# Longer assumed holding times in a plan that deals out PSUM banks

**Profile.** The page is one execution under the profiler, slowest core; times in us unless marked ns, Lnnn a source line. Parts: engine busy times, 40 slices in busy tenths (PEclk is TensorE's granted clock), DMA queues, the critical chain, the costliest instruction groups (busy, mean ns, idle before and its releaser), DMA issues.

```text
span 1658.1 us, 30933 instructions; the slowest of 8 cores (1651.8 to 1658.1 us)
## 1 busy us (share of the span) xinstructions
PE 1580.5 (95%) x10249; PEld 933.2 (56%) x10249; DVE 1163.5 (70%) x1940; ACT 699.2 (42%) x1336; POOL 322.8 (19%) x246
## 2 busy tenths in 40 slices
PE   5899999999999999999989999998999999999995
PEld 4777777654444444544567676776544444445442
DVE  3688888687655656667778888886776566556677
ACT  3566666652211121124377777776522211111233
POOL 2112222100550000003412221220007300000044
PEclk9999999999999999999999999999999999999998
DMA  9960011632471123032260011107413620220022
GB/s 147 175 186 14 14 19 26 118 109 74 88 115 34 19 52 52 7 71 52 34 107 14 14 19 28 20 21 128 121 54 64 115 51 1 52 51 1 13 97 107
DMA packets 67494, 102.96 MB, mean 62 GB/s; under 512 B 20688, under 2 KB 54536, under 8 KB 61196
## 3 DMA queue, kind: packets, MB, share of 16 engines
q0 software_dynamic: 8208, 56.89, 20.6%
q1 hardware_dynamic: 59132, 44.09, 9.4%
HBM read 135.43 MB, written 17.97 MB: 93 GB/s over the span
## 4 chain that ended last, share of the span: by engine, by line
PE 82%; DVE 6%; issue 4%; ACT 3%; DMA 3%; POOL 1%; DVEq 0%; ACTq 0%; POOLq 0%; SPq 0%
PE ps L691 28%; PE ps L666 26%; PE ps L555 16%; PE ps L633 7%; PE ps L564 2%; PE ps L642 1%; DMA XTc<-XBn 1%; DMA WIN<-w_in 1%; DMA S0f<-sh 1%; DVE R L1252 1%; DVE ST L1247 1%; DVE ST L1246 0%; DVE E L1283 0%; PE ps L722 0%; ACT XBn L899 0%
## 5 line engine op out<-in xcount | busy, mean ns | idle before, releaser
L691 PE MATMUL ps<-F,HID 128*128 128x512 bf16 x2176 | 484.0, 380 | 5.1 <-DVE HID L1584 3.9
L666 PE MATMUL ps<-XT,F 128*128 128x512 bf16 (+1 forms) x2560 | 486.8, 347 | 0.0
L1193 ACT ACTIVATE SQ<-ps 128x512 f32<-128x512 f32 (+1 forms) x320 | 170.0, 533 | 696.0 <-PE ps L666 691.4
L555 PE MATMUL ps<-XTc,WIN 128*128 128x256 bf16 (+1 forms) x3264 | 370.3, 271 | 16.6 <-DMA XTc<-XBn 12.0
L1584 DVE SCALAR_TENSOR_TENSOR HID<-ps,SQ 128x512 bf16<-128x512 f32 (+2 forms) x320 | 196.6, 617 | 254.4 <-ACT SQ L1193 251.8
L666 PEld LDWEIGHTS ps<-XT,F 128*128 128x128 bf16 x2560 | 229.6, 98 | 238.1 <-issue 0.7
L691 PEld LDWEIGHTS ps<-F,HID 128*128 128x128 bf16 x2176 | 211.7, 98 | 257.4 <-issue 9.5
L555 PEld LDWEIGHTS ps<-XTc,WIN 128*128 128x128 bf16 x3264 | 309.2, 98 | 62.1 <-issue 21.2
L1556 DVE TENSOR_TENSOR R<-ps,R 128x512 f32<-128x512 f32 x408 | 276.5, 688 | 64.3 <-PE ps L691 63.5
L633 PE MATMUL ps<-WOUT,MIX 128*128 128x512 bf16 x512 | 113.1, 379 | 4.9 <-DVE MIX L1360 3.8
L1680 POOL TENSOR_TENSOR R<-R,LNB 128x1024 f32<-128x1024 f32 x32 | 80.6, 2546 | 189.4 <-PE ps L666 157.7
(11 more groups left out here) (169 smaller groups left out, 1404.1 us busy)
## 6 DMA issues: line engine op xcount, KB each, us to landing
F<-w_ff POOLq DMA_DIRECT2D x32, 1024.0 KB, 13.7
WIN<-w_in POOLq DMA_DIRECT2D x14, 1024.0 KB, 15.2
R<-xp SPq DMA_DIRECT2D x16, 512.0 KB, 16.8
S0f<-sh SPq DMA_DIRECT2D x32, 256.0 KB, 3.1
hs<-S0f SPq DMA_DIRECT2D x32, 256.0 KB, 2.7
yp<-R SPq DMA_DIRECT2D x16, 512.0 KB, 2.7
XTc<-xtp POOLq DMA_DIRECT2D x8, 512.0 KB, 5.3
WOUT<-w_out POOLq DMA_DIRECT2D x2, 2048.0 KB, 46.4
```

The costliest lines, as they stand in the source:

```text
L555: ins = pe.matmul(ps[t.bank][:, k * n:(k + 1) * n], lhsT=WIN[blk][:, dk, col:col + 128], rhs=x[:, dk, 0:n], start=dk == 0, stop=dk == 7)
L666: ins = pe.matmul(ps[t.bank][:, 0:128 * k], lhsT=F1[f][:, dk, fc * 128:(fc + 1) * 128], rhs=XT[b][:, dk, 0:128 * k], start=dk == 0, stop=d ...
L691: ins = pe.matmul(ps[t.bank][:, 0:512], lhsT=hid[:, fk, j * 128:(j + 1) * 128], rhs=F2[f][:, fk, half * 512:(half + 1) * 512], start=u == ...
L1193: act.activation(out=SQ[fc % 2][:, 0:128 * k], in_=ps[t.bank][:, 0:128 * k], func=AF.Square).then_inc(sq_done, 1)
```

**Timings so far.**

| | us |
|---|---|
| median of 3 runs | 1659.67 |
| lowest run | 1659.27 |
| profiled execution, its own time | 1659.64 |
| its span on the slowest core | 1658.1 |
| span, TensorE busy | 1580.5 (95%) |
| span, VectorE busy | 1163.5 (70%) |
| span, ScalarE busy | 699.2 (42%) |
| chain that ended last, on TensorE | 82% |

**Reference program.**

```python
def _layer(x, s_hgrn, conv_buf, ...):
    proj = jnp.einsum('btd,dp->btp', x, w_in)            # 1024 -> 7 blocks of 512
    q, f_pre, i_val, g, gate_b, gate_c, h = jnp.split(proj, SPLITS, axis=-1)
    ...
    o, s_new = _hgrn2(qh, log_f, kh, vh, s_hgrn)         # 4 heads of 128, state 128x128
    o = o * lax.rsqrt(jnp.mean(o * o, axis=-1, keepdims=True) + RMS_EPS)
    o = o.reshape(bsz, t_len, HGRN_WIDTH) * onorm_g * jax.nn.silu(g)
    u = gate_c * h
    full = jnp.concatenate([conv_buf, u], axis=1)
    yc = gate_b * sum(conv_w[j] * full[:, j:j + t_len] for j in range(CONV_K))
    mix = jnp.einsum('btm,md->btd', jnp.concatenate([o, yc], axis=-1), w_out)
    x = _layer_norm(ALPHA * x + mix, ln1_g, ln1_b)
    hid = jnp.square(jax.nn.relu(jnp.einsum('btd,df->btf', x, w_ff1)))
    return _layer_norm(ALPHA * x + jnp.einsum('btf,fd->btd', hid, w_ff2), ln2_g, ln2_b), ...
```

**Patch.** Nine of the holding times are made longer: those of `zc` (C), the mean squares and the outputs, one of two of `zb` (B), and the scores, in the ordinary super-blocks; `second_half` is also called for the first super-block of the first layer. Units are the plan's own.

```diff
     def second_half(l, s):
         t.take("p", (l, 2 * s + 1), 2, 15)
-        z("zc", l, s, 1, 30)
-        t.take("q", (l, 2 * s), 2, 15)
+        z("zc", l, s, 1, 65)
+        t.take("q", (l, 2 * s), 2, 28)
         z("zh", l, s, 1, 15)
-        t.take("o", (l, 2 * s + 1), 4, 60)
+        t.take("o", (l, 2 * s + 1), 4, 100)
         z("zb", l, s, 1, 40)
 
     def super_(l, s):
...
         t.take("kt", (l, s), 4, 15)
-        t.take("sc", (l, 2 * s), 2, 30)
+        t.take("sc", (l, 2 * s), 2, 40)
         if s > 0:
             t.take("v", (l, 2 * s + 1), 16, 20)
-        t.take("sc", (l, 2 * s + 1), 2, 30)
-        z("zc", l, s, 0, 30)
+        t.take("sc", (l, 2 * s + 1), 2, 60)
+        z("zc", l, s, 0, 65)
         z("zh", l, s, 0, 15)
         t.take("p", (l, 2 * s), 2, 15)
-        t.take("o", (l, 2 * s), 4, 60)
-        z("zb", l, s, 0, 40)
+        t.take("o", (l, 2 * s), 4, 110)
+        z("zb", l, s, 0, 60)
         second_half(l, s)
```

**Effect.** Slower: a run takes 0.95% more time than it did.

The kernel after took 1676.45 us (median of 4 runs, 1675.42 to 1679.08); the lowest run of the kernel before took 1659.27 us. The measured ratio of after to before is 1.0095, 95% interval 1.0054 to 1.0136: slower by about 16 us, outside the predicted range of 1651 to 1665 us. In some executions of the kernel before and of the experiments the cores of one die had a much lower granted clock and took longer (one of the kernel before 1829.49 us, at 0.87 to 0.89 on four cores); the ratios leave those out. No engine does more: VectorE is busy for 1162.5 us (1163.5 before), ScalarE for 699.4 us (699.2), and the order of the instructions on every engine is the same.

The account below looks back on a forecast made before the run. TensorE's own work was taken to bound the recurrent stages, where the change acts. 1659.7 us less 4 us of bank waits plus 2 us of new waits gave 1657.7, so about 1658 us, between 1651 and 1665.

Parts of the forecast that it names:

- TensorE's own work bounds the recurrent stages: Both recurrent stages: TensorE busy 332.96 of 340 us in the first layer's, 401.59 of 430 us in the second's.
- only its waits for a bank can change: Recurrent stages: no instruction or engine order changes, so only TensorE's waits for a bank can be given back, 7.1 us.
- 7.1 us of bank waits: Projections' waits on VectorE and ScalarE: 3.6, 2.4 and 1.1 us, all on the path; some 4 us would go.
- The two larger ones: Projections' bank waits: 3.6 us once on the gate products, 2.4 us once on the copy of the values.
- The 1.1 us of the output projection: Output projection's wait on the transposed copy, 1.1 us, held most likely to be another wait for a bank.
- About 2 us of new waits: Every later bank is dealt anew, in the dense stages too; short new waits would add about 2 us.
- The strongest way to slower: One product per super-block behind a held bank, 3.6 us in some 15: 54 us more, 1714 us; over 2% slower: 0.03.
- The 12.0 us for transposed tokens: TensorE's larger wait, 12.0 us for the transposed tokens, is a DMA's and stays.

**Why the prediction was wrong.**

The cause of the measured loss (1676.45 us where 1658 us were predicted) is one pairing: a longer assumed hold of the first `zc`, the projection of C, moved the second `zb`, the projection of B, of almost every super-block into the bank that the chunk state `p` of its second (odd) tile had just filled. VectorE adds up that chunk state, and so empties the bank, only 5.7 to 8.0 us after the product began (core 1, all but each layer's first super-block), behind the convolution of the first half. TensorE then stood 15 times, 27.4 us in all on one core, for that addition. With this one edit made alone the projections waited 26.9 us, 15 times, and the six of its eight cores with a granted clock of 0.987 or more were 15 us longer than before. With the other seven edits made without it the ratio to before was 1.0004. With all eight edits and the chunk state's own hold raised from 15 to 30, which gives its bank back to the next super-block's first projection and little else, the ratio was 1.0013.

Point by point:

- *TensorE's own work bounds the recurrent stages, and only its waits for a bank can change.* Right on the first half: its busy time did not change (333.0 and 333.2 us in the first layer's stage), and the loss is one line of its waits for a bank. Its waits for a DMA changed as well (last point).
- *Of 7.1 us of bank waits about 4 us go.* Too much. The two larger ones still stand: 3.5 us on the gate products and 2.4 us on the copy of the values. Both belong to products whose predecessor the change leaves as it was, which the plan could have told: the 2.4 us comes ahead of the first edited take, and the 3.6 us is the second layer's first `zc` behind its own `zg`, in both plans. The 1.1 us of the output projection went from the list. The seven harmless edits together gave nothing that can be measured.
- *About 2 us of new waits come.* This is the term that failed: 27 us came, in the one pairing. The step behind it was that holding times which are longer, not shorter, make a product behind a bank still held unlikely. But the plan picks the bank that it thinks free first, so a longer hold for one kind makes the other kinds look free sooner than it. The chunk state stayed at 15 units; sixteen 256-column matmuls count as 16 units and take 1.75 us in a run of products, so 15 units are an estimated 1.6 us, where the trace has 5.7 to 8.0 us. The number was as wrong before the change; it cost nothing, because the bank then went to a product that came just as it was freed.
- *The strongest way to slower: one product of every super-block behind a held bank, 15 times 3.6 us, 1714 us.* This was the mechanism, and its count was right. But it was dismissed as unlikely, and its price was taken from an unrelated wait: the wait was 1.3 to 1.7 us in the first layer and mostly 2.3 us in the second, not 3.6 us, so the prediction had no case for a loss of 1%.
- *The 12.0 us for transposed tokens stay.* They did not: 0.4 us are left after, 0.5 us with the one edit alone, and 12.4 us are back when the pairing is exchanged. They belong to the projection right behind the second `zb`: TensorE now stands just ahead of it, and the tokens arrive meanwhile. One wait hides the other, so the second layer lost less than the 2.3 us of each wait.

The net of these two, 26.9 us more and 11.6 us less, is 15.3 us on that core, against 16.3 us in the mean of the eight cores' spans. The waits themselves were to be had ahead of time from two things: who follows whom in the new plan, and the time between a product and its reader in the old trace. In the trace of before, on core 1, the addition ends up to 2.1 us behind the start of the second `zb`; with 0.15 us for the handover that gives 15 waits of 0.8 to 2.3 us, an estimate of 28.9 us, where 27.4 us came. That the waits for tokens would shrink is not in that sum.

The Trainium skill, in "Perfetto Trace Analysis", section "Optimizing Tensor Performance", has independent groups of matmuls rotate through different PSUM banks, so that emptying one overlaps the next group's matmuls. In these traces that overlap is what was lost: every plan here uses all eight banks, and which product follows which was worth 16 us. The Trainium skill, in "Perfetto Trace Analysis", section "Optimization Strategy", says that a gap that repeats on the engine that should be saturated can mean that there isn't enough PSUM for the next tile. Here the gap repeated 15 times, and banks were not short: with one exchange the same eight were enough.

**What to carry to other kernels.**

In a plan that gives each buffer to whoever is thought to need it next, holding times act by their order: making some true and leaving others false can be worse than leaving all of them false alike. Before such a change, list for each product its new predecessor, and set the old trace's time from that predecessor's start to its reader's end beside the time until the new product comes; here one pairing that repeats in every block was worth more than all the others. Then ask whether its wait is new or only takes the place of another: with the seven other edits alone the mean square, a small product of the recurrent stage, waited 8.6 us in 7 places behind a new bank, and the ratio was still 1.0004: it had stood 4.4 us in the same places before, and the waits for tokens behind it shrank by 2.5 us. And look at the kinds that the change does not touch: they are the ones that now look free.

**What the runs showed of the hardware that was not expected.**

Nothing that the kernel's order does not explain. One size is of use: from the end of VectorE's addition to the start of the matmul that waited for it were 0.15 us, before (204.99 to 205.14) as after (207.37 to 207.52), and in the kernel before, where TensorE came to the bank just as it was freed, the whole wait was 0.17 us.
